# Attention over the last tokens, woven into the delta rule's levels and tail

**Trace summary.** The page is one execution under the profiler, slowest core; times in us unless marked ns, Lnnn a source line. Parts: engine busy times, 40 slices in busy tenths (PEclk is TensorE's granted clock), DMA queues, the critical chain, the costliest instruction groups (busy, mean ns, idle before and its releaser), DMA issues.

```text
span 2362.5 us, 33405 instructions
## 1 busy us (share of the span) xinstructions
PE 2223.6 (94%) x12436; PEld 1883.8 (80%) x12436; DVE 1664.6 (70%) x2143; ACT 1151.9 (49%) x1658; POOL 353.9 (15%) x143
## 2 busy tenths in 40 slices
PE   7998999999989989989999999899798848999999
PEld 6887898788878878878988788788697747887777
DVE  5776676698677767766776887777566455658997
ACT  4444465564444444444555644444452144447875
POOL 2541000000034424511000000345001000000000
PEclk9999999999999999999999999999899778999999
DMA  8775644345567657746443446677440003658996
GB/s 299 231 225 156 188 142 135 119 150 169 170 212 238 216 175 233 235 150 203 150 144 115 144 136 202 188 241 227 133 143 20 2 6 110 194 190 295 360 360 219
DMA packets 320169, 426.86 MB, mean 181 GB/s; under 512 B 28192, under 2 KB 220080, under 8 KB 320032
## 3 DMA queue, kind: packets, MB, share of 16 engines
q1 hardware_dynamic: 315904, 412.45, 55.2%
q0 software_dynamic: 4016, 12.56, 1.8%
q10 hardware_dynamic: 112, 0.04, 0.0%
HBM read 423.90 MB, written 1.05 MB: 180 GB/s over the span
## 4 chain that ended last, share of the span: by engine, by line
PE 83%; issue 7%; DVE 5%; ACT 2%; DVEq 1%; DMA 1%; POOL 0%; SPq 0%; POOLq 0%; ACTq 0%
PE ps L267 20%; PE ps L269 20%; PE ps L268 20%; PE ps L518 10%; PE ps L3263 4%; DVE lo L254 2%; PE ps L300 1%; PE ps L1077 1%; DVE room L1162 1%; PE ps L509 1%; DMA raw<-in_w_up 1%; ACT hi L250 1%; PE ps L1285 1%; PE ps L919 1%; PE ps L3285 0%
## 5 line engine op out<-in xcount | busy, mean ns | idle before, releaser
L254 DVE TENSOR_TENSOR lo<-raw,hi 128x1024 fp32r<-128x1024 f32 x737 | 1024.3, 1407 | 422.6 <-ACT hi L250 416.4
L250 ACT CAST hi<-raw 128x1024 fp32r<-128x1024 f32 x737 | 766.4, 1048 | 627.0 <-PE ps L269 479.6
L267 PE MATMUL ps<-hi,xT_hi 128*128 128x512 f32 (+1 forms) x1408 | 561.1, 398 | 5.6 <-issue 4.9
L269 PE MATMUL ps<-hi,xT_lo 128*128 128x512 f32 (+1 forms) x1408 | 548.8, 390 | 0.0
L268 PE MATMUL ps<-lo,xT_hi 128*128 128x512 f32 (+1 forms) x1408 | 548.5, 390 | 0.0
L267 PEld LDWEIGHTS ps<-hi,xT_hi 128*128 128x128 f32 x1408 | 268.7, 191 | 57.7 <-issue 6.5
L269 PEld LDWEIGHTS ps<-hi,xT_lo 128*128 128x128 f32 x1408 | 267.7, 190 | 56.0
L268 PEld LDWEIGHTS ps<-lo,xT_hi 128*128 128x128 f32 x1408 | 268.6, 191 | 50.5
L694 POOL TENSOR_SCALAR room<-room,vecs 128x1536 f32<-128x1536 f32 x28 | 131.1, 4684 | 235.2 <-DMA room<-in_w_ada 235.2
L267 PE MATMUL ps<-xT_hi,hi 128*128 128x256 f32 (+1 forms) x560 | 163.3, 292 | 0.0
L269 PE MATMUL ps<-xT_hi,lo 128*128 128x256 f32 (+1 forms) x560 | 158.2, 282 | 0.0
(11 more groups left out here) (535 smaller groups left out, 3173.8 us busy)
## 6 DMA issues: line engine op xcount, KB each, us to landing
raw<-in_w_mix_in SPq DMA_DIRECT2D x368, 256.0 KB, 2.9
raw<-in_ffn_w_in SPq DMA_DIRECT2D x352, 256.0 KB, 3.4
raw<-in_ffn_w_out SPq DMA_DIRECT2D x176, 256.0 KB, 2.9
raw<-in_w_gate SPq DMA_DIRECT2D x128, 256.0 KB, 4.8
raw<-in_w_up SPq DMA_DIRECT2D x128, 256.0 KB, 5.9
raw<-in_w_down SPq DMA_DIRECT2D x128, 256.0 KB, 5.1
room<-in_w_ada SPq DMA_DIRECT2D x32, 768.0 KB, 6.3
raw<-in_w_branch SPq DMA_DIRECT2D x96, 256.0 KB, 3.0
```

Of the source, the lines that this page charges most:

```text
L250: nc.scalar.copy(hi[c.hi_slot][:, 0:c.cols], raw[c.slot][:, 0:c.cols]).then_inc(rounded, 1)
L254: nc.vector.tensor_tensor(lo[c.slot][:, 0:c.cols], raw[c.slot][:, 0:c.cols], hi[c.hi_slot][:, 0:c.cols], ALU.subtract).then_inc(split, 1)
L267: pe.matmul(out, a[0], b[0], start=start, stop=False)
L269: return pe.matmul(out, a[1], b[0], start=False, stop=stop)
```

**Old kernel.**

| | before |
|---|---|
| median time | 2363.73 us |
| profiled execution: time / span | 2364.53 / 2362.5 us |
| TensorE busy | 2223.6 us (94% of the span) |
| VectorE busy | 1664.6 us (70%) |
| ScalarE busy | 1151.9 us (49%) |
| GpSimd busy | 353.9 us (15%) |
| TensorE granted clock, mean | 0.964 of full speed |

**Task.**

```python
proj = modulate(rms_norm(x), shift1, scale1) @ w_in
(g_q, g_k, g_v, g_z, g_a, g_b, s_q, s_k, s_v) = split(proj)

# branch 1: gated delta rule, 8 heads of 64, chunks of 64 tokens
q, k, v = split(silu(causal_conv(g_q, g_k, g_v)));  q, k = l2_norm(q) * 64 ** -0.5, l2_norm(k)
t_mat = inverse(eye + strict(kb @ k.T * decay))        # triangular, by levels
u, w = t_mat @ vb, t_mat @ (kb * exp(G))
for each chunk:
    v_new = u - w @ state
    o     = qg @ state + attn @ v_new
    state = state * exp(g_last) + k_dec.T @ v_new
gdn_out = rms_norm(o, out_norm) * silu(g_z)

# branch 2: attention over the last 128 tokens, 8 query heads, 2 key heads of 64
q = rope(rms_norm(s_q, q_norm), positions);  k = rope(rms_norm(s_k, k_norm), positions)
scores = where(in_window, q @ k.T * 64 ** -0.5, -inf)
mx = max(scores.max(), sink);  p = exp(scores - mx);  swa_out = (p / (p.sum() + exp(sink - mx))) @ s_v

x = x + gate1 * (concat(gdn_out, swa_out) @ w_out)
# then 32 routed experts on x
```

**Patch.** The phase barrier between the delta rule and the attention is removed, and with it the attention's own steps on each engine. The angles of the rotation move to the head of VectorE's projection stage. The squares and scalings of the attention's norm go to ScalarE, one head at a time. The rotation goes to VectorE between the masks and the subtractions of levels 1 to 4. TensorE turns q and k by pairs of heads behind levels 4 and 5, multiplies scores between the tail's products, and turns weights and multiplies values behind the tail's output. The softmax's division moves to the branch's output, and the delta rule's output norm gets its squares from ScalarE, with `out_norm` multiplied into the gate on GpSimd. The first six chunks of `w_out` are rounded on ScalarE during the levels, and the product takes the attention's half of the features first. Several buffers and banks move with it. The new steps in their place, and the functions that they call:

```diff
     def leave(eng, phase):
 
         eng.drain()
         eng.sem_inc(phase_left, 1)
         eng.wait_ge(phase_left, phase * 4 + 4)
-        carry(eng)
...
+            window.pool_norm(pool)
+            window.pool_gate(pool)
+            for e in range(2):
+                pool.wait_ge(pow_asked, power(2 + e))
+                c = slice(H2 * e, H2 * (e + 1))
+                nc.gpsimd.tensor_tensor(self.rs_[:, c], self.ss[:, c], const("minus_half")[:, 0:H2], ALU.pow).then_inc(pow_done, 1)
...
+                if v == LEVELS - 1:
+                    window.pe_turn_k(pe)
...
+                if v == LEVELS - 2:
+                    window.pe_turn_q(pe)
             low, high = self.halves
+            window.pe_scores(pe, 0)
...
+            window.pe_scores(pe, 1)
...
+            window.pe_scores(pe, 2)
             for e in range(2):
+                self.pe_start(pe, e)
+            window.pe_scores(pe, 3)
             for e in range(2):
+                self.pe_state(pe, e)
             for e in range(2):
+                self.pe_values(pe, e)
+            window.pe_weights(pe, 0)
+            window.pe_weights(pe, 1)
             for e in range(2):
+                self.pe_out(pe, e)
+            for i in range(H2):
+                window.pe_values(pe, i)
+                if i + 2 < H2:
+                    window.pe_weights(pe, i + 2)
...
+            window.act_squares(act)
             window.trig(act)
-            nc.scalar.activation(z_2, z_2, ACT.Silu)
+            window.act_scale(act)
+            nc.scalar.activation(z_2, z_2, ACT.Silu).then_inc(self.act_step, 1)
+            out_2.round_above(act)
+            act.wait_ge(window.roped, TT)
+            out_2.round_below(act)
+            for n in range(3):
+                window.act_turned(act, n)
...
+            for g in range(KV2):
+                window.act_exp(act, g)
+            for i in range(H2):
+                window.act_weights(act, i)
+                if i == 1:
+                    for e in range(2):
+                        act.wait_ge(self.tail, self.OUT + e)
+                        nc.scalar.activation(self.out_sq[e], ps[:, self.OUT_BANK[e], :], ACT.Square).then_inc(self.act_step, 1)
+            window.act_branches(act, (2, 3))
+            window.act_branches(act, (0, 1))
...
-            window.angles(dve)
...
+                if v == 1:
+                    dve.wait_ge(window.trig_done, 1)
+                    window.rope_weights(dve, 0)
+                    window.rope_products(dve, 0)
+                elif v == 2:
+                    window.rope_sums(dve, 0)
+                elif v == 3:
+                    window.rope_weights(dve, 1)
+                    window.rope_products(dve, 1)
+                elif v == 4:
+                    window.rope_sums(dve, 1)
...
+            window.dve_scores(dve, 0)
             for e in range(2):
                 dve.wait_ge(self.lt, 2 * LEVELS + e + 1)
                 V.tensor_copy(self.U[e][HD2:P], ps[HD2:P, self.U_BANK[e], :]).then_inc(self.masked, 1)
+            window.dve_scores(dve, 1)
+            window.dve_peaks(dve, 0)
+            window.dve_scores(dve, 2)
+            quarter = lambda b, n: ps[:, b, 256 * n:256 * (n + 1)].rearrange("p (h n) -> p h n", n=HD2)
             for e in range(2):
                 dve.wait_ge(self.tail, self.U0 + e)
+                V.tensor_copy(self.vn[e][:, 0:4, :], quarter(self.START_BANK[e], 0)).then_inc(self.tail_done, 1)
+            window.dve_scores(dve, 3)
             for e in range(2):
                 dve.wait_ge(self.tail, self.STATE + e)
+                s = self.rows(quarter(self.VNEW_BANK[e], 0), e)
                 V.tensor_copy(self.rows(self.st, e), s)
                 V.tensor_scalar(self.rows(self.stn, e), s, -1.0, None, ALU.mult).then_inc(self.tail_done, 1)
+            window.dve_peaks(dve, 1)
             for e in range(2):
                 dve.wait_ge(self.tail, self.VNEW + e)
+                V.tensor_copy(self.vn[e][:, 4:8, :], quarter(self.VNEW_BANK[e], 1)).then_inc(self.tail_done, 1)
+            for g in range(KV2):
+                window.dve_inverse(dve, g)
+            for e in range(2):
+                self.dve_moment(dve, e)
+            out_2.split_some(dve, 0, 4)
+            for g in range(KV2):
+                window.dve_out(dve, g)
+            self.dve_finish(dve, 0)
+            window.dve_branches(dve, (2, 3))
+            self.dve_finish(dve, 1)
+            out_2.split_some(dve, 4, NH)
+            window.dve_branches(dve, (0, 1))
...
             qkv, conv = self.qkv, delta.convolve
+            window.angles(dve)
...
+        def act_squares(self, act):
+            for t in range(TT):
+                for i in range(self.HEADS):
+                    src = self.head(q_s, t, i) if i < H2 else self.head(kv_s, t, i - H2)
+                    at = t * self.HEADS + i
+                    ins = nc.scalar.activation(self.junk[:, at, :], src, ACT.Square, accum_out=self.ss[:, at:at + 1])
+            ins.then_inc(self.squared, 1)
...
+        def act_scale(self, act):
+            act.wait_ge(self.normed, 1)
+            for t in range(TT):
+                for i in range(self.HEADS):
+                    src = self.head(q_s, t, i) if i < H2 else self.head(kv_s, t, i - H2)
+                    at = t * self.HEADS + i
+                    ins = nc.scalar.mul(self.qk[:, t, i, :], src, self.rs_[:, at:at + 1])
+                ins.then_inc(self.scaled, 1)
...
+        def act_exp(self, act, g):
+            act.wait_ge(self.peaked, g + 1)
+            for i in range(self.GQ):
+                for t, c in enumerate((slice(0, P), slice(P, 3 * P))):
+                    s = self.s[g][:, i, c]
+                    nc.scalar.activation(s, s, ACT.Exp, bias=self.nmx[g][:, t, i:i + 1], accum_out=self.sums[g][:, t, i:i + 1])
+            nc.scalar.activation(self.esink[g], self.esink[g], ACT.Exp).then_inc(self.exped, 1)
...
+        def pe_turn_q(self, pe):
+            pe.wait_ge(self.roped, TT)
+            for n in range(2):
+                for j in (2 * n, 2 * n + 1):
+                    for t in range(TT):
+                        at = (j % 2 * TT + t) * P
+                        ins = pe.transpose(ps[:, self.SCORE_BANK[n], at:at + P], self.qk[:, t, 2 * j:2 * j + 2, :].rearrange("p h d -> p (h d)"), ident)
+                ins.then_inc(self.turned, 1)
...
+        def pe_scores(self, pe, j):
+            if j == 0:
+                pe.wait_ge(self.qkT_done, 3)
+            else:
+                pe.wait_ge(self.masked, 2 * j)
+            g = 2 * j // self.GQ
+            for e in range(2):
+                pe.matmul(ps[:, self.SCORE_BANK[e], 0:P], self.rows(self.qT, e)[:, j, 0, :], self.rows(self.kT, e)[:, g, 0, :], start=True, stop=True)
+            for e in range(2):
+                ins = pe.matmul(ps[:, self.SCORE_BANK[e], P:3 * P], self.rows(self.qT, e)[:, j, 1, :],
+                                self.rows(self.kT, e)[:, g].rearrange("p t n -> p (t n)"), start=True, stop=True)
+            ins.then_inc(self.scored, 1)
+
+        def pe_weights(self, pe, i):
+            g = i // self.GQ
+            pe.wait_ge(self.exped, g + 1)
+            if i < 2:
+                pe.wait_ge(self.masked, H2)
+            else:
+                pe.wait_ge(self.wT_done, i - 1)
+            for n in range(3):
+                ins = pe.transpose(ps[:, self.SCORE_BANK[i % 2], n * P:(n + 1) * P], self.s[g][:, i % self.GQ, n * P:(n + 1) * P], ident)
+            ins.then_inc(self.w_turned, 1)
+
+        def pe_values(self, pe, i):
+            g, h = divmod(i, self.GQ)
+            pe.wait_ge(self.wT_done, i + 1)
+            w, v = self.wT[g][:, h, :], kv_s[:, :, (KV2 + g) * HD2:(KV2 + g + 1) * HD2]
+            o0, o1 = (ps[:, self.OUT_BANK[g], 256 * t + h * HD2:256 * t + (h + 1) * HD2] for t in range(TT))
+            pe.matmul(o0, w[:, 0:P], v[:, 0, :], start=True, stop=True)
+            pe.matmul(o1, w[:, P:2 * P], v[:, 0, :], start=True, stop=False)
+            ins = pe.matmul(o1, w[:, 2 * P:3 * P], v[:, 1, :], start=False, stop=True)
+            if h == self.GQ - 1:
+                ins.then_inc(self.out_done, 1)
+
+        def pe_branches(self, pe, which):
+            pe.wait_ge(self.ready, self.BRANCH if 2 in which else self.DELTA)
+            for kp in which:
+                if kp < 2:
+                    pe.wait_ge(feat_split, self.turn.value(kp + 2))
+                self.turn.pe(pe, kp, self.turn_bank(kp))
...
+        def pool_norm(self, pool):
+            pool.wait_ge(self.squared, 1)
+            nc.gpsimd.tensor_scalar(self.ss, self.ss, 1.0 / HD2, RMS_EPS, ALU.mult, ALU.add)
+            pool.drain()
+            nc.gpsimd.tensor_tensor(self.rs_, self.ss, const("minus_half")[:, 0:20], ALU.pow).then_inc(self.normed, 1)
+
+        def rope_weights(self, eng, t):
+            E = nc.vector
+            eng.wait_ge(self.scaled, t + 1)
```

(239 more changed lines are left out.)

150 lines of the change are left out of this document (11 added, 139 removed).

**Effect.** Run time went down by 1.4%.

The changed kernel takes 2333.27 us, the median of 4 runs (2329.14 to 2334.32), against 2365.07 us of the kernel before, now with a fourth run (2363.28 to 2369.48). The ratio is 0.9859, with a 95% interval of 0.9846 to 0.9871: about 32 us less. The profiled execution took 2333.26 us, its span is 2331.4 us.

The account below looks back on a forecast made before the run. Waits, not an engine's throughput, were taken to bound the 91 us from last level to split branch. A gain of 45 us less 5 for rotation and 2 for turns, 38 us net, gave 2326 us, 8 in 10 between 2314 and 2340.

Parts of the forecast that it names:

- The main cause: From the last level subtraction to the split branch, 91 us: waits bound the kernel, not an engine's throughput.
- 46 us for that stretch: Last level to first product with `w_out`: expected 46 us in place of 91, a gain of 45 us.
- the row that the prediction scaled: TensorE's 48.9 us of recorded work in the stretch, scaled by clock to about 34 us, 18.5 and 15.6.
- charged 5 us: Rotation in the levels: not wholly hidden, about 8 us of operations, partly given back by TensorE's products; 5 us charged.
- 2 us for the turns: Turns of q and k on TensorE: cost 1 to 2 us more, 2 us in the sum.
- The forecast's 8 us: VectorE's rotation: sixteen or so operations of up to 0.49 us come to about 8 us.
- Angles ahead of the projections: Angles moved earlier: about 2 us off the delta rule's path, may cost as much earlier.
- 45 - 5 - 2: Net gain of 38 us: 45 us from the stretch, less 5 us rotation and 2 us turns.
- The other side: In-order queues make both chains wait, nothing overlaps: 92 us against 91, 2365 us; no chance of its own given.

**Why the prediction came out on the right side, with too large a gain.**

The prediction was 2326 us (2314 to 2340), a gain of 38 us; measured were 2333.27 us and 32 us.

- **The main cause was named rightly.** It said that waits bound this part of the kernel: delta rule's tail, its norm and gate, the attention's norm and rotation, and the attention stood one behind another, for 91 us from the last level to the product with `w_out`, with TensorE idle for 27 us. The change makes them overlap, and the stretch measures 51.8 us instead of 91.5 us, 39.7 us less, while busy times stay within 10 us. Runs part the 32 us, taken off one after another: with scores, softmax and values put back behind the tail the kernel took 2347.50 us (14.2 us), with the rotation and the gate put back ahead of them as well 2356.03 us (8.5 us more), and 9.5 us remain to the kernel before, 2365.57 us beside them, which no run isolates (the barrier is among them) and most of which the traces show as the attention's norm on VectorE: the rotation came 9 us behind the gate before, and comes at once in that last kernel. The parts aren't additive: the rotation alone put back behind the levels cost 14.4 us.

- **Mis-sized: 46 us for that stretch.** The prediction counted TensorE's work there as 49 us as recorded and as 34 us if scaled by its clock, and chose 46 us in all, without saying which clock the woven stretch would have. TensorE has hardly a gap left, 33.41 us busy of 34 us from 1869 to 1903 us, and still its granted clock fell to 0.50 at 1869 us and stayed there to about 1910 us. TensorE at its lower clock is what bounds the stretch after the change. The run with 34 more products of 128x512 in it, which nothing reads, kept the clock at 1.00, brought the stretch to 44.7 us and the kernel to 2322.59 us, although the added products take some 8 us themselves (an estimate: 34 times 0.23 us, the distance of such products at the full clock). So the 6 us by which the stretch came out longer than forecast are the clock's, not those of engines that wait for each other. The trace before held the warning: the row that the prediction scaled has TensorE busy in the tail for 27.65 of 28 us at a granted clock of only 0.67. The fall stands in the middle of that work, without a gap:

```profile
1862.47 0.43 PE L2345 MATMUL ps<-room,xT_work 128*128 128x64 f32 x2
1862.84 0.69 PE L2346 MATMUL ps<-hi_ring,room 64*128 64x64 f32 x2
```

- **Left out: the product with `w_out`.** It was taken as unchanged. From its first split to the first sum taken up by VectorE it was 18.0 us before (1941.99 to 1959.96 us) and is 22.0 us now (1905.09 to 1927.10 us): its first ten products run at the lower clock, 0.43 us apart instead of 0.23 us, and the second half of the branches is turned in the middle of it. With the clock held by the added wide products it was 20.0 us. From there to the end of the span the changed kernel takes 1.8 us more than the one before (404.3 against 402.5 us); the six traces lie between 401.2 and 404.5 us there, so no cause is shown for it.

- **Rotation in the levels: charged 5 us, with 2 us for the turns; together they cost 4.2 us.** From the first mask of level 1 to the last subtraction it was 27.4 us before (1823.01 to 1850.45 us) and is 31.6 us after (1821.71 to 1853.31 us), for a rotation of 7.9 us, as long as it takes where VectorE does it alone. The forecast's 8 us for it held, though its longest operation takes 0.69 us and not 0.49 us. As the prediction said, TensorE's products run on meanwhile, and VectorE's next subtractions find them done.

- **Angles ahead of the projections: free, where the prediction left open what they cost there.** VectorE does them from 1716 us on, where it otherwise waits for ScalarE, and the masks of level 1 come 0.9 us earlier for it, once the 0.4 us by which the two traces already differ there are taken off.

- **The sum.** Stretch -39.7, levels +4.2, product +4.0, behind it +1.8, angles -0.9, ahead of all this -0.4: -31.0 us, against 31.1 us between the spans. Against the forecast's 45 - 5 - 2 that is 5 us less in the stretch and 6 us lost in and behind the product, with 3 us saved on levels and turns and 1 us ahead of them: the errors offset each other in part, but the sign and most of the size come from the cause that was named. The other side, 2365 us with the in-order queues making the two chains wait for one another, did not come near: TensorE's queue has next to no gap.

**What to carry to other kernels.**

Two dependent chains that stand one behind the other, each leaving the engines half idle, are worth weaving, even where the throughput of no engine seems to bind; price the result by the busiest engine's own work over the woven stretch, at the clock that it has there. Then look at the granted clock of that stretch after the change: full occupation by small products did not hold it in this tail, and a few wide products without use gave back 10.7 us.

**What was not expected of the hardware.**

TensorE's granted clock fell from 1.00 to 0.50 in the middle of continuous work. From 1854 to 1869 us it was recorded busy for 14.96 of 15 us, with products of 64 to 256 columns, most of them with a weight load of their own, and at 1869.32 us the pairs went from 0.43 to 0.69 us. With 34 products of 512 columns among them the clock stayed. In the kernel before it fell in the same products, those of the new values, at 1862.84 us. That the products are small is not enough to explain the fall: in the levels of the kernel before TensorE worked without a gap on products of 64 columns only, and at 1.00. The first row is from the levels, where the products follow each other far more closely, the second from the tail just ahead of the fall, the third from behind it:

```profile
1830.00:1840.00 10.00, 10.00 (x347) 10.00 (x345) 7.18 (x11) 0.00 (x0) 0.00 (x0) 1.00 0.01 3
1855.00:1860.00 5.00, 4.96 (x45) 4.79 (x43) 2.00 (x6) 1.16 (x2) 0.00 (x0) 1.00 0.00 0
1865.00:1870.00 5.00, 5.00 (x18) 4.10 (x17) 0.42 (x1) 0.00 (x0) 0.00 (x0) 0.50 0.01 3
```

The clock also came back amid the tail's products: with the rotation put behind the levels it rose to 1.00 at 1879 us and fell again at 1886 us, with TensorE busy for 7.96 of the 8 us from 1878 to 1886 us.

The Trainium skill, page "TensorE: Matmul & The Clock Gate", section "Why this matters for your kernels", ties a fall of the clock to idle gaps between bursts of products. The run with the rotation behind the levels agrees, 8.9 us of idleness and then 0.50; the falls without a gap are not foreseen by that advice, and here the measurement decides. Which property of the wide products holds the clock, no run here separates.
